# Routed experts of a two-layer block: blocks dealt over four weight slots in pairs, repeated weight loads skipped, only filled rows moved

## What was changed

Expert e belongs to stream e mod 4, and a stream always uses the same weight slot. In a stream the blocks of one expert follow each other, and a block whose expert is the one already in the slot issues its loads with a false condition. The number of rounds is 16 plus the most extra blocks that any stream has; a stream that is done early goes through empty blocks. Two blocks (streams 0 and 1, or 2 and 3) are handled as one pair: gate and up of a pair in matrix products of 512 columns, and the down products of the pair before behind them. Gate and up loads of a pair wait for the gate and up products two pairs before, its down loads for the down products two pairs before. Empty rows get an index beyond the bound of the indirect DMAs of gather and of the new scatter, which writes each output row to place 6 * token + choice. The rows come back by plain loads of three rows per token issued by SyncE. The zero fill of the rows of extra blocks is gone, and ScalarE makes the copies of transposed tokens alone. The matrix of one-hots that places the rows is 128 columns wide in layer 0 (58 before) and 83 in layer 1 (46 before).

```diff
-def extra_blocks(tokens):
-    n = tokens * TOPK // SLOTS
-    return (n + NSLOT - 1) // NSLOT * NSLOT
+def most_rounds(tokens):
+    return NE // NSLOT + tokens * TOPK // SLOTS
+AHEAD = 3
+SKIP = 64
+NOWHERE = 8192.0
...
-        yd = [nc.dram_tensor(f"expert_rows{l}", ((NE + extra_blocks(nt_of(l) * P)) * SLOTS, D), f32).ap()
-  for l in range(DEPTH)]
+        yd = [nc.dram_tensor(f"expert_rows{l}", (nt_of(l) * P * TOPK, D), f32).ap() for l in range(DEPTH)]
         xgb = [hreg[:, i * D:(i + 1) * D] for i in range(2)]
         xTb = [hreg[:, (2 + i) * D:(3 + i) * D] for i in range(2)]
-        yb = [tmp[:, i * 512:(i + 1) * 512] for i in range(NSLOT)]
-        silub, hidb, hidTb = ([tmp[:, at + i * P:at + (i + 1) * P] for i in range(2)] for at in (2048, 2304, 2560))
-        NBACK = 8
-        backb = [(vreg if i < 4 else qkreg)[:, (2 + i % 4) * D:(3 + i % 4) * D] for i in range(NBACK)]
+        yb = [tmp[:, i * D:(i + 1) * D] for i in range(2)]
+        silub, hidb, hidTb = (tmp[:, at:at + 2 * P] for at in (2048, 2304, 2560))
+        NBACK = 3
+        backb = [vreg[:, 0:3 * D], vreg[:, 3 * D:6 * D], qkreg[:, 3 * D:6 * D]]
...
-        ge(pe, sem(f"xT0_copied{l}"), q)
-        ge(pe, sem(f"xT1_copied{l}"), q)
+        ge(pe, sem(f"xT_copied{l}"), q)
...
-    def gate_up(b, j, ks):
-        w = slot[j][:, 0:4096].rearrange("p (a k n) -> p a k n", a=2, k=KO)
-        xT = xTb[j // 2].rearrange("p (k s) -> p k s", k=KO)[:, :, j % 2 * SLOTS:(j % 2 + 1) * SLOTS]
+    def gate_up(q, h, ks):
+        w = [slot[2 * h + i][:, 0:4096].rearrange("p (a k n) -> p a k n", a=2, k=KO) for i in range(2)]
+        xT = xTb[h].rearrange("p (k s) -> p k s", k=KO)
         for k in ks:
-            for m in range(2):
-                last = mm(bank[2 + j % 2][m * SLOTS:(m + 1) * SLOTS, 0:2 * P].rearrange("p (a n) -> p a n", a=2),
-                          xT[:, k, :], w[:, :, k, m * P:(m + 1) * P], start=(k == 0), stop=(k == KO - 1))
+            for i in range(2):
+                last = mm(bank[2 + h][i * SLOTS:(i + 1) * SLOTS, :].rearrange("p (a n) -> p a n", a=2),
+                          xT[:, k, i * SLOTS:(i + 1) * SLOTS], w[i][:, :, k, :], start=(k == 0), stop=(k == KO - 1))
         return last
-    def hidden_T(b, j):
-        ge(pe, sem(f"hidden{l}"), b + 1)
-        ge(pe, sem(f"hidT_copied{l}"), b - 1)
-        mm(bank[4 + j % 2][:, 0:P], hidb[j % 2], ident, start=True, stop=True).then_inc(sem(f"hidT{l}"), 1)
-    def down(b, j):
-        ge(pe, sem(f"hidT_copied{l}"), b + 1)
-        ge(pe, sem(f"y_out{l}"), b - 1)
-        w = slot[j][:, 4096:6144].rearrange("p (m n) -> p m n", m=2)
+    def hidden_T(q):
+        ge(pe, sem(f"hidden{l}"), q + 1)
+        for m in range(2):
+            last = mm(bank[4][:, m * P:(m + 1) * P], hidb[:, m * P:(m + 1) * P], ident, start=True, stop=True)
+        last.then_inc(sem(f"hidT{l}"), 1)
+    def down(q, h, g):
+        for i in range(2):
+            pe.wait_ge(sem(f"down_loaded{l}_{2 * h + i}"), (g + 1) * 16)
+        ge(pe, sem(f"hidT_copied{l}"), q + 1)
+        ge(pe, sem(f"y0_out{l}"), q)
+        ge(pe, sem(f"y1_out{l}"), q)
+        w = [slot[2 * h + i][:, 4096:6144].rearrange("p (m n) -> p m n", m=2) for i in range(2)]
         for m in range(2):
             for half in range(2):
-                last = mm(bank[6 + j % 2][half * SLOTS:(half + 1) * SLOTS, :], hidTb[j % 2][:, m * SLOTS:(m + 1) * SLOTS],
-                          w[:, m, half * 512:(half + 1) * 512], start=(m == 0), stop=(m == 1))
+                for i in range(2):
+                    last = mm(bank[6 + half][i * SLOTS:(i + 1) * SLOTS, :],
+                              hidTb[:, m * P + i * SLOTS:m * P + (i + 1) * SLOTS],
+                              w[i][:, m, half * 512:(half + 1) * 512], start=(m == 0), stop=(m == 1))
         last.then_inc(sem(f"down{l}"), 1)
-    def group(g):
-        for j in range(NSLOT):
-            b = g * NSLOT + j
-            first = isinstance(b, int) and b == 0
-            if j % 2:
-                tokens_T(g * 2 + (j + 1) // 2, (j + 1) // 2 % 2)
-            pe.wait_ge(sem(f"we{l}_{j}_loaded"), (g + 1) * 48)
-            if j % 2 == 0:
-                ge(pe, sem(f"xT0_copied{l}"), g * 2 + j // 2 + 1)
-                ge(pe, sem(f"xT1_copied{l}"), g * 2 + j // 2 + 1)
-            ge(pe, sem(f"hidden{l}"), b - 1)
-            gate_up(b, j, range(KO // 2))
+    def round_of(g):
+        for h in range(2):
+            q = g * 2 + h
+            first = isinstance(q, int) and q == 0
+            tokens_T(q + 1, (h + 1) % 2)
+            for i in range(2):
+                pe.wait_ge(sem(f"gate_up_loaded{l}_{2 * h + i}"), (g + 1) * 32)
+            ge(pe, sem(f"hidden{l}"), q - 1)
+            gate_up(q, h, range(KO // 2))
             if not first:
-                hidden_T(b - 1, (j - 1) % NSLOT)
-            gate_up(b, j, range(KO // 2, KO)).then_inc(sem(f"gate_up{l}"), 1)
+                hidden_T(q - 1)
+            gate_up(q, h, range(KO // 2, KO)).then_inc(sem(f"gate_up{l}"), 1)
             if not first:
-                down(b - 1, (j - 1) % NSLOT)
+                down(q - 1, 1 - h, g if h else g - 1)
     tokens_T(0, 0)
-    group(0)
+    round_of(0)
     with pe.Fori(1, ng) as g:
-        group(g)
-    hidden_T(ng * NSLOT - 1, NSLOT - 1)
-    down(ng * NSLOT - 1, NSLOT - 1)
-    pe.wait_ge(sem(f"y_out{l}"), ng * NSLOT)
-    pe.wait_ge(sem(f"hidT_copied{l}"), ng * NSLOT)
-    pe.wait_ge(sem(f"xT0_copied{l}"), ng * 2 + 1)
-    pe.wait_ge(sem(f"xT1_copied{l}"), ng * 2 + 1)
+        round_of(g)
+    hidden_T(ng * 2 - 1)
+    down(ng * 2 - 1, 1, ng - 1)
...
+def rows_back(l):
+    sp.wait_ge(sem(f"all_stored{l}"), 1)
+    for c in range(nt_of(l) * 2):
+        if c >= NBACK:
+            sp.wait_ge(sem(f"added{l}"), (c - NBACK + 1) * 3)
+        t, half = c // 2, c % 2
+        sp.dma_start(backb[c % NBACK],
+                     yd[l][t * P * TOPK:(t + 1) * P * TOPK, :].rearrange("(p k) d -> p (k d)", k=TOPK)
+                     [:, half * 3 * D:(half + 1) * 3 * D]).then_inc(sem(f"back{l}_{c % NBACK}"), 16)
...
-            sp.wait_ge(sem(f"down{l - 1}"), ng_before * NSLOT - (NSLOT - 1 - m))
-            if m:
-                sp.wait_ge(sem(f"added{l - 1}"), 16)
+            sp.wait_ge(sem(f"down{l - 1}"), ng_before * 2 - 1)
...
+        if l and m == 1:
+            rows_back(l - 1)
...
-    def expert(e, j):
+    def gates(e, j, cond=None):
         for at, w in ((0, w_exp_gate), (2048, w_exp_up)):
-            sp.dma_start(slot[j][:, at:at + 2048], w[l, bass.ds(e, 1)].rearrange("o (p k) n -> p (o k n)", k=KO))\
-                .then_inc(sem(f"we{l}_{j}_loaded"), 16)
-        sp.dma_start(slot[j][:, 4096:6144].rearrange("p (m n) -> p m n", m=2), w_exp_down[l, bass.ds(e, 1)].rearrange("o (m p) n -> p (o m) n", m=2))\
-            .then_inc(sem(f"we{l}_{j}_loaded"), 16)
+            sp.dma_start(slot[j][:, at:at + 2048], w[l, bass.ds(e, 1)].rearrange("o (p k) n -> p (o k n)", k=KO), cond=cond)\
+                .then_inc(sem(f"gate_up_loaded{l}_{j}"), 16)
+    def downs(e, j, cond=None):
+        sp.dma_start(slot[j][:, 4096:6144].rearrange("p (m n) -> p m n", m=2),
+                     w_exp_down[l, bass.ds(e, 1)].rearrange("o (m p) n -> p (o m) n", m=2), cond=cond)\
+            .then_inc(sem(f"down_loaded{l}_{j}"), 16)
     product(sp, ("m", l, 1, nt - 1))
-    expert(0, 0)
+    gates(0, 0)
+    downs(0, 0)
     sp.wait_ge(sem(f"h2_{l}"), nt)
-    expert(2, 2)
-    expert(3, 3)
+    for j in (2, 3):
+        gates(j, j)
+        downs(j, j)
     product(sp, ("sd", l, nt - 1, 1))
-    expert(1, 1)
-    HAND = NE // NSLOT - 1
-    with sp.Fori(1, HAND) as g:
-        for j in range(NSLOT):
-            sp.wait_ge(sem(f"down{l}"), (g - 1) * NSLOT + j + 1)
-            expert(g * NSLOT + j, j)
+    gates(1, 1)
+    downs(1, 1)
     sp.wait_ge(sem(f"routed{l}"), 1)
-    ng = sp.value_load(ngt[0:1, 0:1], min_val=0, max_val=extra_blocks(nt * P) // NSLOT) + NE // NSLOT
-    with sp.Fori(HAND, ng) as g:
-        for j in range(NSLOT):
-            e = sp.value_load(tab[0:1, bass.ds(g * NSLOT + j, 1)], min_val=0, max_val=NE - 1)
-            sp.wait_ge(sem(f"down{l}"), (g - 1) * NSLOT + j + 1)
-            expert(e, j)
+    ng = sp.value_load(ngt[0:1, 0:1], min_val=0, max_val=most_rounds(nt * P) - NE // NSLOT) + NE // NSLOT
+    with sp.Fori(1, ng) as g:
+        for h in range(2):
+            e = [sp.value_load(tab[0:1, bass.ds(g * NSLOT + 2 * h + i, 1)], min_val=0, max_val=2 * SKIP - 1)
+                 for i in range(2)]
+            sp.wait_ge(sem(f"gate_up{l}"), g * 2 + h - 1)
+            for i in range(2):
+                gates(e[i] % SKIP, 2 * h + i, e[i] < SKIP)
+            sp.wait_ge(sem(f"down{l}"), g * 2 + h - 1)
+            for i in range(2):
+                downs(e[i] % SKIP, 2 * h + i, e[i] < SKIP)
     ng_before = ng
+rows_back(DEPTH - 1)
...
-                store(b - 1, (j - 1) % NSLOT)
+        ge(act, sem(f"gate_up{l}"), q - 1)
```

(156 more changed lines are left out.)

125 lines of the change are left out of this document (48 added, 77 removed).

## The computation

```python
def moe_ffn(t, w_router, router_bias, w_eg, w_eu, w_ed, w_sg, w_su, w_sd):   # t (N, 1024)
    scores = sigmoid(t @ w_router)                                           # 64 experts, 8 groups
    ...                                                                      # best 4 groups, best 6 experts
    w = chosen scores / their sum * 2.5
    routed = sum over the 6 chosen e of w[e] * ((silu(t @ w_eg[e]) * (t @ w_eu[e])) @ w_ed[e])
    shared = (silu(t @ w_sg) * (t @ w_su)) @ w_sd
    return shared + routed
# w_eg, w_eu: (64, 1024, 256) per layer, w_ed: (64, 256, 1024): 3 MiB of weights for one expert
```

## Where the time went without the edit

| what | value |
|---|---|
| median of 3 runs | 2308.4 us (2308.26 to 2309.75) |
| span of the profiled execution | 2306.6 us |
| TensorE busy | 1895.5 us (82%) |
| VectorE busy | 618.4 us (27%) |
| ScalarE busy | 368.0 us (16%) |
| GpSimd busy | 138.4 us (6%) |
| HBM read, written | 608.97 MB, 60.82 MB |
| chain that ended last | PE 54%, DMA 32%, DVE 5% |

### One profiled run, no edit

One profiled execution on the slowest core, in us unless ns is written; L12 is line 12 of the kernel. 1 busy time (PEld: TensorE's weight loads), 2 busy tenths in 40 slices (PEclk: granted clock), 3 DMA queues, 4 the chain that ended last, 5 costly groups with the idle time before them and its releaser, 6 DMA issues.

```text
span 2306.6 us, 30729 instructions
## 1 busy us (share of the span) xinstructions
PE 1895.5 (82%) x11496; PEld 1073.2 (47%) x11496; DVE 618.4 (27%) x1370; ACT 368.0 (16%) x767; POOL 138.4 (6%) x200
## 2 busy tenths in 40 slices
PE   2899987989888888887887389968888888888883
PEld 1544474655544444444444255545644444444441
DVE  1100165534411111111121530255511111111214
ACT  2110133443100000000000231235200000000001
POOL 0000000000000000000000400000010000000002
PEclk7999998988999899889899799979889998999996
DMA  7947103816289999999999822200589999999995
GB/s 277 386 160 268 54 35 110 297 42 246 91 356 419 419 419 419 420 419 419 420 418 420 310 110 73 73 1 1 237 343 420 418 419 420 418 420 419 419 419 195
DMA packets 171811, 670.72 MB, mean 291 GB/s; under 512 B 18202, under 2 KB 18916, under 8 KB 133988
## 3 DMA queue, kind: packets, MB, share of 16 engines
q1 hardware_dynamic: 127060, 551.33, 59.4%
q0 software_dynamic: 21632, 80.75, 9.1%
q10 hardware_dynamic: 23056, 37.77, 4.4%
HBM read 608.97 MB, written 60.82 MB: 290 GB/s over the span
## 4 chain that ended last, share of the span: by engine, by line
PE 54%; DMA 32%; DVE 5%; ACT 3%; SPq 3%; issue 2%; POOL 1%; ACTq 0%; DVEq 0%; POOLq 0%
DMA wreg<-in_w_exp_down 26%; PE bank L803 14%; PE bank L386 7%; PE bank L392 6%; PE bank L819 5%; PE bank L694 4%; PE bank L359 3%; PE bank L718 2%; DMA qkreg<-in_w_exp_down 2%; PE bank L811 2%; DMA vreg<-in_w_exp_down 1%; SPq L930 1%; PE bank L793 1%; SPq L862 1%; PE bank L791 1%
## 5 line engine op out<-in xcount | busy, mean ns | idle before, releaser
L803 PE MATMUL bank<-wreg,hreg 128*64 128x256 f32 x2304 | 334.1, 441 | 110.5 <-DMA wreg<-in_w_exp_down 108.6
L803 PEld LDWEIGHTS bank<-wreg,hreg 128*64 128x64 f32 x2304 | 176.9, 156 | 239.4 <-issue 168.9
L803 PE MATMUL bank<-qkreg,hreg 128*64 128x256 f32 x1152 | 163.9, 434 | 65.3 <-DMA qkreg<-in_w_exp_down 65.1
L1219 ACT ACTIVATE tmp<-bank 128x128 f32<-128x128 f32 x144 | 40.0, 278 | 899.7 <-PE bank L803 899.7
L1690 DVE COPY tmp<-bank 128x128 f32<-128x128 f32 x144 | 42.0, 292 | 499.2 <-PE bank L811 499.2
L803 PE MATMUL bank<-vreg,hreg 128*64 128x256 f32 x1152 | 148.0, 401 | 21.9 <-DMA vreg<-in_w_exp_down 21.9
L386 PE MATMUL bank<-hreg,wreg 128*128 128x512 f32 (+2 forms) x416 | 159.8, 543 | 0.0
L392 PE MATMUL bank<-wreg,hreg 128*128 128x512 f32 (+1 forms) x384 | 157.2, 570 | 2.7 <-ACT hreg L1003 2.7
L803 PEld LDWEIGHTS bank<-qkreg,hreg 128*64 128x64 f32 x1152 | 85.2, 152 | 141.6 <-DMA qkreg<-in_w_exp_down 94.8
L1695 DVE COPY tmp<-bank 128x512 f32<-128x512 f32 x144 | 99.6, 692 | 163.9 <-PE bank L819 163.9
L819 PE MATMUL bank<-wreg,tmp 128*64 128x512 f32 x576 | 135.8, 592 | 0.0
(11 more groups left out here) (255 smaller groups left out, 2024.4 us busy)
## 6 DMA issues: line engine op xcount, KB each, us to landing
wreg<-in_w_exp_gate SPq DMA_DIRECT2D x72, 1024.0 KB, 12.6
wreg<-in_w_exp_up SPq DMA_DIRECT2D x72, 1024.0 KB, 15.1
wreg<-in_w_exp_down SPq DMA_DIRECT2D x72, 1024.0 KB, 18.5
wreg<-in_w_mod SPq DMA_DIRECT2D x18, 2048.0 KB, 8.6
qkreg<-in_w_exp_gate SPq DMA_DIRECT2D x36, 1024.0 KB, 13.2
qkreg<-in_w_exp_up SPq DMA_DIRECT2D x36, 1024.0 KB, 15.3
qkreg<-in_w_exp_down SPq DMA_DIRECT2D x36, 1024.0 KB, 18.7
vreg<-in_w_exp_gate SPq DMA_DIRECT2D x36, 1024.0 KB, 11.9
```

The costliest lines, as they stand in the source:

```text
L803: last = mm(bank[2 + j % 2][m * SLOTS:(m + 1) * SLOTS, 0:2 * P].rearrange("p (a n) -> p a n", a=2), xT[:, k, :], w[:, :, k, m * P:(m + 1) ...
```

## Expected

The prediction took transfers at 419 GB/s to set the pace of both expert loops. Its terms, loops, way back and one-hots, summed as 2308 - 30 - 32 - 11 + 4 = about 2239 us; it predicted 2238 us, 2180 to 2295.

## On the chip

Change in run time: -2.6%.

| | before | after |
|---|---|---|
| median | 2309.07 us (2308.26 to 2311.82, 4 runs) | 2249.99 us (2245.97 to 2253.56, 4 runs) |
| ratio | | 0.974, 95% interval 0.9727 to 0.9754 |
| span of the profiled execution | 2306.6 us | 2251.7 us |
| TensorE busy | 1895.5 us | 1847.0 us |
| bytes of all DMA packets | 670.72 MB | 561.86 MB |

What follows compares the result with a forecast made beforehand.

Steps and rivals of the forecast that it cites:

- the time of a pair that loads two new experts: In the expert loops: about 17 us in layer 0 and 16.4 in layer 1, bytes at 419 GB/s plus half a microsecond.
- the way back: Behind each loop: plain loads bring the first row's add 5 to 6 us earlier, 11 us in all.
- The bytes: In both expert loops before: 3.67 MB or 8.76 us a block, 76 and 68 blocks, thus 667 and 595 us.
- Rounds: In the expert loops: 20 or 21 in layer 0 and 17 or 18 in layer 1, set by the fullest stream.
- A pair bound by TensorE: In the expert loops: a pair with a skipped load takes about 13 us.
- the half microsecond for later releases: In the expert loops: time lost to later releases in each pair with two new experts, on top of its bytes.
- Without waits the clock was to stay up: In pairs with a skipped load: TensorE's clock should stay up without waits, part of the about 13 us a pair.
- The loops: Expert loops: layer 0 637 us (30 less), layer 1 560 us (35 less, or 28 against what it seemed to take).
- Routing: Ahead of the expert loops: wider one-hots cost about 4 us more.
- The zero fill: Zero fill of the rows of extra blocks: it ran beside TensorE's work, so removing it gives nothing.
- The slower case: Expert loops: lopsided streams (22 or 23 rounds, then 18), DMA idle 2 us a pair, pairs near 18 us: about 2350 us.

## Afterwards

### Why the prediction was right, and where its steps missed

Forecast were 2238 us, 2180 to 2295, and most likely faster; 2250 us was measured. The main cause is the one that was named: the expert loops were limited by transfers, and the change takes bytes out of them. The two loops went from 1251.4 to 1171.9 us; 10.7 of these 79.5 us are not gained but moved ahead of the first product, to the wait for the first weights. With the repeated loads put back alone (50 MB) the loops took 54 us more and the kernel 2312 us; with the unfilled rows put back alone (41 MB) 24 us and 2294 us; with both, the loops took 1250.4 us and the kernel 2355 us. So the bytes were worth 78.5 us in the loops, and the rest of the new form (pairs, wider products, new order of the loads) cost them some 10 us at equal bytes. Two steps of the forecast failed all the same: the time of a pair that loads two new experts, and the way back.

Point by point:

- The bytes: 8.76 us a block at 419 GB/s before, for 76 and 68 blocks, gave 667 and 595 us (76 times 8.76 is 666); the loops took 662.9 and 588.5. Right, within 1.1%.
- Rounds: 20 or 21 and 17 or 18 were expected from the number of extra blocks; there are 19 and 17. The deal was more even than that. Had a pair with two new experts taken the forecast's time, fewer rounds would have brought more than was measured.
- A pair bound by TensorE was put at 13 us and takes 12.69. In layer 0, 10 of 37 intervals between the ends of two pairs' gate and up products are that short or shorter, in layer 1 5 of 33.
- A pair with two new experts was put at 17 and 16.4 us, its bytes and half a microsecond. The intervals other than the short ones have a mean of 17.47 and 17.25 us. This step failed by its size: the half microsecond for later releases was too little. The change frees the gate and up parts of a slot early, but SyncE issues the loads into them behind down loads that still wait (all of its 18 waits between 800 and 1100 us end with a down product). So two pairs turn in a cycle, in the one looked at 35.7 us, of which products take 11.3 us, SyncE's issuing 5.0 us and the landing 19.2 us. When SyncE read its table ahead and issued the gate and up loads in front of the down loads, the kernel took 2180 us; with the reads ahead but the old order it took 2263. The Trainium skill says in Perfetto Trace Analysis, section Optimization Strategy, that the same gap coming back on the engine that should be busy can mean too few buffers for the next tile. The gap is there (at 1748.35 us TensorE had been idle for 2.3 us, with the DMA down to 242 GB/s shortly before), but the buffers were enough: the kernel of 2180 us has the same ones.
- Without waits the clock was to stay up. It did in the pairs that had none (3.58 us for sixteen products), but 42 of the 72 pairs took 4.9 us or more for their first sixteen gate and up products, nearly always after TensorE had stood idle, and the forecast had no term for that; in the kernel of 2180 us it was 24 pairs.
- The loops were thus forecast to give 30 and 28 to 35 us. They gave 50.3 and 29.2 us, the first less 11 us that only moved over the border of the stage.
- The way back was forecast 11 us shorter and is longer: 9.8 and 1.3 us more until the first add, less 4.7 us of faster adds, so 6.4 us lost. This step failed. It took an add that the chain of waits showed at 1303.5 us for the first one, 18 us after the end of the last products. The trace of the kernel before has the first add 9.6 us after them, and the chain had merely come back to VectorE late. What the change put there is a scatter that waits for the scatter before it, both of them beside the next layer's loads (6.6 and 7.1 us, against 2.1 without such loads; with all 128 rows moved, 7.2 against 3.4). The plain loads of the rows behind them took 7.2 us beside the weight loads and 6.1 without.
- Routing was put at 4 us more. Layer 1 alone lost 9.6 us, mostly because its first gather landed after 8.55 us instead of 5.29 and two pairs' rows are transposed before the first product; the wider one-hots were 2.4 us of it.
- The zero fill was forecast to give nothing; the stage that held it went from 564.3 to 564.1 us. Right.
- The slower case was put at 2350 us, but 44 to 46 pairs and 36 pairs of 18 us are 1440 to 1476 us, some 180 or more above the 1262 us of before, so by its own terms it was 2480 us or more. It did not come: the rounds were 19 and 17.

That the total came within 12 us is in part luck, as misses cancelled: fewer rounds than feared against slower pairs, a longer way back and longer routing.

### What to carry to other kernels

Taking bytes from a loop that transfers limit pays only until the next limit, here 12.7 us of products a pair, or some 17.4 us of a cycle of products, issue and landing; price a saving pair by pair, not as bytes over rate. When one queue serves buffers that come free at different times, issue first what is free first and needed first: an order of loads alone was worth 83 us of 2263. To read what lies behind a loop, take the first instruction of the next stage from the trace itself, as the chain of waits shows only the pieces that ended last.

### What the runs showed of the hardware

- A row with an index beyond the bound is no longer 4 KB but is still a packet. The kernel after and the one that moves all rows have the same 142368 packets; 23578 against 13594 of them are under 512 B. The 9984 between are the 4608 unfilled rows each way and six gathers of 128 rows behind the last rounds, and 40.85 MB over 9984 is 4092 B each: all but 4 B of a row. The packets of 4 B in GpSimd's queue took 9 ns each on the average, those of 4096 B 163 ns. A load with a false condition, by contrast, moved nothing: its packets are missing.
- The HBM line of a profile's page doesn't see skipped loads. It reads 610.23 MB with the repeats skipped and with them loaded, while the packets differ by 50.33 MB.
- A gather by indirect DMA with a bound kept GpSimd 1027 ns, one without 962 ns (medians).
- Sixteen product records of 512 columns by 64 rows take 3.58 us in gate and up, and the 32 of 256 columns before took 3.76 (two pieces of 1.88 us): 5% for half the instructions.
